# A depthwise convolution on TensorE, from 31 diagonal matrices to four taps by 32 channels in the rows and four groups of 32 output columns

**Profile.** One profiled execution on the slowest core, in us unless ns is written; L12 is line 12 of the kernel. 1 busy time (PEld: TensorE's weight loads), 2 busy tenths in 40 slices (PEclk: granted clock), 3 DMA queues, 4 the chain that ended last, 5 costly groups with the idle time before them and its releaser, 6 DMA issues.

```text
span 3497.1 us, 47880 instructions; the slowest of 8 cores (3463.7 to 3497.1 us)
## 1 busy us (share of the span) xinstructions
PE 3070.4 (88%) x17652; PEld 1494.8 (43%) x17652; DVE 1211.4 (35%) x1945; ACT 753.4 (22%) x1486; POOL 160.8 (5%) x161
## 2 busy tenths in 40 slices
PE   2777769898988669999988899989799999999996
PEld 1444434343433235444544444434444444444442
DVE  3122331434343522222123202121464355346437
ACT  3111233343434401111144310100401100100012
POOL 0000000111111100000000000000000000000000
PEclk9888779999998589999999999999799999999998
DMA  6222424556556442232133344483233444444343
GB/s 157 37 37 37 90 86 65 158 117 161 121 158 127 155 83 38 33 55 33 28 58 49 58 67 71 71 186 52 46 63 68 69 67 73 73 73 72 66 71 123
DMA packets 217711, 284.41 MB, mean 81 GB/s; under 512 B 6816, under 2 KB 170272, under 8 KB 212529
## 3 DMA queue, kind: packets, MB, share of 16 engines
q0 software_dynamic: 167376, 163.65, 31.0%
q1 hardware_dynamic: 50111, 117.70, 10.1%
HBM read 399.64 MB, written 48.74 MB: 128 GB/s over the span
## 4 chain that ended last, share of the span: by engine, by line
PE 78%; DMA 11%; ACT 5%; issue 3%; DVE 2%; DVEq 0%; SPq 0%; ACTq 0%; POOLq 0%
PE bank L613 65%; DMA sg_s<-S 3%; PE tbank L738 3%; PE bank L738 3%; DMA S<-sg_in 3%; PE bank L759 2%; DMA wslot<-w_in 2%; PE tbank L759 2%; DMA wslot<-w_out 1%; DMA p_x<-x_pre 1%; PE bankOS L825 1%; ACT S0b L1205 1%; DMA m_x<-x_main 1%; DMA sct<-sc_in 0%; ACT f_junk L1032 0%
## 5 line engine op out<-in xcount | busy, mean ns | idle before, releaser
L613 PE MATMUL bank<-wslot,fT 128*128 128x512 bf16 (+1 forms) x2304 | 501.3, 379 | 0.0
L613 PE MATMUL bank<-hfT,wslot 128*128 128x512 bf16 (+1 forms) x3072 | 474.9, 318 | 0.8 <-ACT hfT L1057 0.8
L613 PE MATMUL bank<-hT,wslot 128*128 128x512 bf16 (+1 forms) x2560 | 471.2, 345 | 1.7 <-SPq L1838 1.7
L1720 DVE TENSOR_TENSOR x<-bank,x 128x512 f32<-128x512 f32 (+1 forms) x576 | 397.0, 690 | 100.4 <-DVE x L1720 70.6
L613 PEld LDWEIGHTS bank<-wslot,fT 128*128 128x128 bf16 (+1 forms) x2304 | 226.0, 99 | 271.7 <-issue 10.1
L613 PEld LDWEIGHTS bank<-hfT,wslot 128*128 128x128 bf16 x3072 | 231.1, 98 | 246.7 <-issue 6.0
L613 PEld LDWEIGHTS bank<-hT,wslot 128*128 128x128 bf16 x2560 | 218.2, 99 | 242.5 <-issue 10.5
L1338 ACT ACTIVATE xs<-bank 128x512 f32<-128x512 f32 (+1 forms) x192 | 84.1, 471 | 828.6 <-PE bank L613 828.4
L1707 DVE SCALAR_TENSOR_TENSOR fT<-bank,xs 128x512 bf16<-128x512 f32 (+1 forms) x192 | 96.9, 533 | 382.8 <-ACT xs L1338 382.8
L613 PE MATMUL bank<-wslot,hpT 128*128 128x512 bf16 (+1 forms) x1024 | 176.2, 333 | 53.8 <-DMA wslot<-w_in 52.6
L613 PE MATMUL bank<-ub,dg 128*128 128x512 bf16 x992 | 217.1, 378 | 0.0
(11 more groups left out here) (202 smaller groups left out, 2723.5 us busy)
## 6 DMA issues: line engine op xcount, KB each, us to landing
wslot<-w_ff POOLq DMA_DIRECT2D x32, 2048.0 KB, 14.6
wslot<-w_in POOLq DMA_DIRECT2D x20, 2048.0 KB, 17.7
S<-sg_in SPq DMA_DIRECT2D x64, 512.0 KB, 4.0
sg_s<-S SPq DMA_DIRECT2D x64, 512.0 KB, 3.6
wslot<-w_in POOLq DMA_DIRECT2D x28, 1024.0 KB, 13.8
p_x<-x_pre SPq DMA_DIRECT2D x8, 1024.0 KB, 8.9
m_x<-x_main SPq DMA_DIRECT2D x8, 1024.0 KB, 4.9
wslot<-w_o_gla POOLq DMA_DIRECT2D x4, 2048.0 KB, 14.9
```

Source lines behind the costliest of these rows:

```text
L613: ins = e.matmul(out, lhsT=l, rhs=r, start=(i == 0), stop=(i == n - 1))
L1720: e.tensor_tensor(out=x1[tb][0:T, cg * 512:(cg + 1) * 512], in0=pbank[B.of[key]][0:T, :], in1=x1[tb][0:T, cg * 512:(cg + 1) * 512], op=ALU ...
```

**Timings so far.**

- time, median of 3 runs: 3507.7 us (3491.98 to 3825.83)
- profiled execution: its time / span of its slowest core: 3498.87 us / 3497.1 us
- TensorE busy with matmuls: 3070.4 us (88%)
- VectorE / ScalarE / GpSimd busy: 1211.4 us (35%) / 753.4 us (22%) / 160.8 us (5%)
- chain that ended last: TensorE 78%, DMA 11%, ScalarE 5%, issue 3%, VectorE 2%
- matmuls with dg and ub, 128x512, x992: 217.1 us
- granted TensorE clock, mean of the slowest core: 0.934 of full speed

**Task.**

```python
u = glu_a * jax.nn.sigmoid(glu_b)                 # (B, T, 2048), two slices of h @ w_in
u_ext = jnp.concatenate([s_conv, u], axis=1)      # 30 earlier rows ahead
c = lax.conv_general_dilated(u_ext, w_dw[:, None, :], window_strides=(1,), padding='VALID',
                             dimension_numbers=('NWC', 'WIO', 'NWC'),
                             feature_group_count=CONV_CHANNELS) + b_dw     # 31 taps, one channel at a time
c = layernorm(c, g_ln, b_ln)
y_b = jax.nn.silu(c) @ w_pw2
```

**Patch.** Four taps share one matmul. A tile u4 holds, for one group of 32 channels, u shifted by 0, 1, 2 and 3 tokens in its four quarters of 32 partitions; SyncE makes it with 16 DMAs per chunk (32 partitions by 1,600 elements of 2 bytes each), from ub to one of two u4 tiles. The weights dg are 32 matrices of 128x32 per chunk. Each matmul has 128 rows and writes 32 PSUM partitions, and eight of them (4 taps each, the 32nd tap is zero) make one group of 32 channels: 32 matmuls per block in place of 31. The samples' history and tokens now lie in ub behind the prompt's. The convolution of a chunk is moved behind the GLU matmuls of the next chunk.

```diff
-            ring(("conv", cc, g), rda)   # banks: conv of a chunk, behind ut of the same chunk
+        if cc:
+            for g in range(3):
+                ring(("conv", cc - 1, g), rda)
+        ring(("ut", cc), rda)
...
     def pe_conv(e):
+        def taps(cc):
+            e.wait_ge(*dg_ok.at(cc))
+            e.wait_ge(*ld_u4[cc % 2].at(cc))
+            for g in range(3):
+                key = ("conv", cc, g)
+                free(e, key)
+                bk = pbank[B.of[key]]
+                for k in range(8):
+                    for j in range(4):
+                        lhsT = dg[cc % 2][:, j * 8 + k, :]
+                        if g < 2:
+                            c0 = 2 + g * 512 + 4 * k
+                            ins = e.matmul(bk[32 * j:32 * j + 32, :], lhsT=lhsT, rhs=u4[cc % 2][:, j, c0:c0 + 512],
+                                           start=(k == 0), stop=(k == 7))
+                        else:
+                            rhs = u4[cc % 2][:, j, 1056:1600].rearrange("p (s t) -> p s t", t=34)[:, :, 4 * k:4 * k + 4]
+                            ins = e.matmul(bk[32 * j:32 * j + 32, 0:64].rearrange("p (s t) -> p s t", t=4), lhsT=lhsT, rhs=rhs,
+                                           start=(k == 0), stop=(k == 7))
+                ins.then_inc(mm.sem, 1)
...
+            if cc:
+                taps(cc - 1)
             e.wait_ge(*u_ok.at((cc, "smp")))
             key = ("ut", cc)
...
-            e.wait_ge(*dg_ok.at(cc))
-            for g in range(2):
-                key = ("conv", cc, g)
-                free(e, key)
-                group(e, key, pbank[B.of[key]],
-                      [(dg[cc % 2][:, w, :], ub[cc % 2][:, 2 + w + g * 512:2 + w + g * 512 + 512]) for w in range(31)])
-            e.wait_ge(*u_ok.at((cc, "ue")))
-            key = ("conv", cc, 2)
-            free(e, key)
-            group(e, key, pbank[B.of[key]][:, 0:64].rearrange("p (s t) -> p s t", t=4),
-                  [(dg[cc % 2][:, w, :], ue[:, :, w:w + 4]) for w in range(31)])
+        taps(15)
...
     def dve_conv(e):
-            in1 = bass.AP(wv.tensor, wv.offset, [list(wv.ap[0]), [1, 31], [0, 128]])
+            in1 = bass.AP(wv.tensor, wv.offset, [list(wv.ap[0]), [1, 32], [0, 32]])
...
     def sp_program(e):
+        for cc in range(16):
+            e.wait_ge(*u_ok.at((cc, "ue")))
+            if cc >= 2:
+                e.wait_ge(*mm.at(("conv", cc - 2, 2)))
+            for j in range(4):
+                for r in range(4):
+                    e.dma_start(out=u4[cc % 2][32 * r:32 * r + 32, j, :],
+                                in_=ub[cc % 2][32 * j:32 * j + 32, r:r + 1600]).then_inc(ld_u4[cc % 2].sem, 16)
+            if cc < 14:
+                hist(cc + 2)
```

More of the change, by code:

```diff
@@ L18 @@
     0, 128, 256, 384, 512, 576, 640, 704, 720, 736, 738)
-CW = 866
+K_ID32 = 866
+CW = 898
 TG = ((0, 512), (512, 512), (1024, 64))
@@ L86, in build_program @@
     w_o_gla = din("w_o_gla", [D, D])
-    wdw_t = din("wdw_t", [128, 16, 31])
+    wdw_t = din("wdw_t", [128, 16, 4, 8])
     vec_t = din("vec_t", [128, 48])
@@ L131, in build_program @@
     cst = at("cst", AC, (CW,), F32)
[L132 to L141, removed]
+    ident_b = at("ident_b", AC + 3616, (128,), BF16)
+    onesm_b = at("onesm_b", AC + 3872, (128,), BF16)
+    w_a2b = at("w_a2b", AC + 4128, (1024,), F32)
+    ggn_b = at("ggn_b", AC + 8224, (512,), F32)
+    walr = at("walr", AC + 10272, (16, 16), BF16)
+    eps_t = at("eps_t", AC + 10784, (1,), F32)
+    one_t = at("one_t", AC + 10816, (1,), F32)
+    vecT = at("vecT", AC + 10848, (48,), F32)
+    wdwT = at("wdwT", AC + 11040, (16, 4, 8), F32)
+    hp_tail = at("hp_tail", AC + 13088, (16, 32), BF16)
     ident_f = cst[:, K_ID:K_ID + 128]
+    id32 = cst[:, K_ID32:K_ID32 + 32]
     mask = cst[:, K_MASK:K_MASK + 128]
@@ L179, in build_program @@
     qk, vv = [], []
-    for i, (o_qk, o_vv) in enumerate(((R3 + 4352, R3 + 13568), (R3 + 21760, AC + 13920))):
+    for i, (o_qk, o_vv) in enumerate(((R3 + 4352, R3 + 13568), (R3 + 21760, AC + 14112))):
         qk.append(at("qk%d" % i, o_qk, (9, 512), BF16))
@@ L208, in build_program @@
     cb = at("cb", R3, (16, NT), BF16)
[L209 to L216, removed]
+    u4 = [at("u4_%d" % i, R4 + i * 12800, (4, 1600), BF16) for i in range(2)]
+    ub = several("ub", R4 + 25600, 2, (1604,), BF16)
+    sg = [at("sg0", R4 + 32064, (512,), F32), at("sg1", R5 + 16384, (512,), F32)]
+    sgS = at("sgS", R4 + 34112, (96,), F32)
+    usm = at("usm", AC + 10272, (64,), F32)
+    u32 = at("u32", AC + 10528, (32,), F32)
+    dg = several("dg", AC + 14112, 2, (32, 32), BF16)
+    sct = several("sct", AC + 18208, 2, (4, 128), F32)
     utm = at("utm", R5, (D,), F32)
@@ L271, in build_program @@
     dg_ok = Tally(nc, "s_dve_diag")
+    ld_u4 = [Tally(nc, "s_ld_taps%d" % i, 16) for i in range(2)]
+    ub_z = Tally(nc, "s_dve_pad_zero")
     ld_sct = [Tally(nc, "s_ld_sct%d" % i, 16) for i in range(2)]
@@ L454, in build_program @@
         ring(("sb_", cc), rda)
+        if cc:
+            for g in range(3):
+                ring(("conv", cc - 1, g), rda)
         ring(("ut", cc), rda)
-        for g in range(3):
-            ring(("conv", cc, g), rda)
+    for g in range(3):
+        ring(("conv", 15, g), rda)
     first = []
@@ L578, in build_program @@
         sct_z.plan(i)
+        ub_z.plan(i)
     st_sc.plan("old")
@@ L581, in build_program @@
         dg_ok.plan(cc)
+        for _ in range(16):
+            ld_u4[cc % 2].plan(cc)
         ld_sct[cc % 2].plan(cc)
@@ L1254, in act_conv, with taps @@
     def act_conv(e):
+        def taps(cc):
+            for g in range(3):
+                c0, n = TG[g]
+                key = ("conv", cc, g)
+                e.wait_ge(*mm.at(key))
+                e.activation(out=cb[:, cc, c0:c0 + n], in_=pbank[B.of[key]][:, 0:n], func=AF.Identity,
+                             bias=vecT[:, cc:cc + 1]).then_inc(rda.sem, 1)
         for cc in range(16):
@@ L1607, in dve_conv @@
             e.memset(sct[i], 0.0).then_inc(sct_z.sem, 1)
+            e.memset(ub[i][:, 1600:1604], 0.0).then_inc(ub_z.sem, 1)
         for cc in range(16):
-            in0 = bass.AP(ident_b.tensor, ident_b.offset, [list(ident_b.ap[0]), [0, 31], [1, 128]])
-            wv = wdwT[:, cc, :]
-            in1 = bass.AP(wv.tensor, wv.offset, [list(wv.ap[0]), [1, 31], [0, 128]])
+            in0 = bass.AP(id32.tensor, id32.offset, [list(id32.ap[0]), [0, 32], [1, 32]])
+            wv = wdwT[:, cc]
+            in1 = bass.AP(wv.tensor, wv.offset, [list(wv.ap[0]), [1, 32], [0, 32]])
             if cc >= 2:
@@ L1616, in dve_conv @@
             e.wait_ge(*mm.at(key))
-            if cc:
-                e.wait_ge(*mm.at(("conv", cc - 1, 2)))
+            if cc >= 2:
+                e.wait_ge(*ld_u4[cc % 2].at(cc - 2))
+            ue = ub[cc % 2][:, 1056:1600].rearrange("p (s t) -> p s t", t=34)
             for s4 in range(4):
@@ L1808, in sp_program, with hist @@
         e.dma_start(out=sc_s[:, 0:26, :], in_=sc_in[:, 4:30, :]).then_inc(st_sc.sem, 16)
-        for cc in range(16):
+        def hist(cc):
             if cc < 2:
@@ L1814, in sp_program @@
             e.dma_start(out=sct[cc % 2][0:120, :, :], in_=sc_v[:, :, cc * 128:(cc + 1) * 128]).then_inc(ld_sct[cc % 2].sem, 16)
+        hist(0)
+        hist(1)
+        e.wait_ge(*ub_z.at(1))
+        for cc in range(16):
+            e.wait_ge(*u_ok.at((cc, "ue")))
+            if cc >= 2:
+                e.wait_ge(*mm.at(("conv", cc - 2, 2)))
[5 more added lines that the diff above has]
+                hist(cc + 2)
         e.wait_ge(*rda.at(("ut", 15)))
@@ L1897, in _consts @@
     c[:, K_ONESM:K_ONESM + 128] = 1.0 / 2048
+    c[:, K_ID32:K_ID32 + 32] = np.tile(np.eye(32, dtype=np.float32), (4, 1))
     return c
@@ L1913 @@
                                                  f(b_ln)[0].reshape(16, 128)], axis=0).T)
-    wdw_t = np.ascontiguousarray(f(w_dw)[0].reshape(31, 16, 128).transpose(2, 1, 0))
+    wdw_t = np.zeros((8, 4, 16, 4, 32), np.float32)
+    wdw_t.reshape(32, D)[0:31] = f(w_dw)[0]
+    wdw_t = np.ascontiguousarray(wdw_t.transpose(1, 4, 2, 3, 0)).reshape(128, 16, 4, 8)
     shared = {
```

**After the run.** The edit saved 5.0% of the run time.

The changed kernel takes 3322 to 3329 us where the kernel before takes 3492 to 3508 us: a ratio of 0.950 (95% interval 0.945 to 0.956), 5% faster, some 170 us. In some executions of either kernel the cores of one die run at a lower granted clock and end some per cent later; they are left out of all comparisons here, and where the one profiled execution of a run was such, the cores of the other die are compared.

What follows compares the result with a forecast made beforehand. The prediction took TensorE to bound the convolution stage. Its terms summed as 3498 - 144 (taps) - 17 (wait for u) + 13 (last copies) = 3350 us, set at 3360 for collisions with weight loads, range 3330 to 3445.

Steps and rivals of the forecast that it cites:

- the cost of the taps: Convolution of a chunk on TensorE: from 15.0 us to 6 us, 9 us less, 144 us in all.
- collisions: Collisions with the weight loads: the forecast was set at 3360 us where the terms summed to 3350.
- the wait ahead of the transposes: TensorE's wait for u, 1.07 us a chunk, disappears behind the moved convolution matmuls: 17 us less.
- the end of the stage: Behind the last chunk the new copies are not hidden: about 13 us stand open.
- What bounds the stage: Convolution stage: TensorE bounds it, its matmuls following each other without a gap, with DMA mostly idle.
- The four groups at once: Four 32-column groups of a step run at once: a block costs 1.75 us, a chunk 4.9 us.
- imperfect overlap: Allowance in a chunk's convolution on TensorE: 6 us taken instead of 4.9 us.
- the samples' taps: Samples' matmuls in the convolution: stay at 0.045 us per instruction, 1.4 us a chunk.
- The copies: New DMAs, 1.64 MB a chunk: 6 us on all engines, 22 us on four; hidden except behind the last chunk.
- The ways to slower: Groups do not overlap, or weight loads serialize with matmuls, plus the copies' tail; slower by over 2% had chance 0.08.
- No overlap of the groups: Convolution matmuls of the four column groups run one after another, with the copies' tail added: about 3515 us.
- Weight loads in series with the matmuls: Convolution weight loads, 97 ns each, 96 per chunk, add 9 us a chunk; near 3600 us together with no overlap.

**Why the prediction was wrong about the size, and right about the mechanism.**

**The time.** 3360 us was forecast with a range from 3330; measured were 3322 to 3329. The way and the mechanism held. The step that failed is the cost of the taps, put at 6 us a chunk and measured at 4.1: it makes 30 of the 34 us between the forecast and the sum below. The 10 us for collisions did not occur, and the wait ahead of the transposes (1 us) and the end of the stage (5 us) went the other way.

**What bounds the stage** was right: TensorE, but for about 1 us of waiting a chunk before the change, and without a gap after it (busy 119.95 of 120 us in the middle of the stage).

**The four groups at once: the term that failed.** For four groups that run fully at once the prediction worked out 4.9 us a chunk and then took 6 "for imperfect overlap". The runs show 4.1 us. A tap of 512 columns costs 0.057 us in a stream where a full one costs 0.219, 3.8 of the possible 4 times: 64 of them take 3.65 us against 3.5 with full overlap, so there was little to allow for. And the samples' taps had been held at 0.045 us each, 1.4 us a chunk, as if that were the price of an instruction; in four groups they cost 0.0146, 0.47 us a chunk. So the saving was 16 x (15.0 - 4.1) = 174 us, not 144. Even with its 4.9 us the prediction's terms add up to 3498 - 162 - 17 + 13 = 3332 us, near the lower end of its range: the range had no room for the samples' taps to overlap.

This saving is the main cause of the gain, and the overlap is shown by order alone: with the same matmuls, weights and copies, but each group's 24 matmuls of a chunk in a row, a tap cost 0.226 us and the kernel took 3489.45 us, practically the time of the kernel before (3498.43 and 3502.94 us beside it). With eight matmuls of a group in a row a tap cost 0.127 us, and the kernel took 65 us more than with the groups in turn.

The Trainium skill (TensorE: Matmul & The Clock Gate, Packing small matmuls) gives 2.38 times for three column tiles of 512 columns; here four gave 3.8 times in a long stream.

**The wait ahead of the transposes.** Forecast 17 us. The part of the period that is not taps fell from 32.15 - 15.0 = 17.2 to 20.3 - 4.1 = 16.2 us, about 1.0 a chunk, so 16 us. The move alone, put into the kernel before, gave about 25 us, a ratio of 0.993 (0.991 to 0.995).

**The copies.** That they hide was right, and it hangs on the move: with the new taps directly behind their own chunk's transposes TensorE waited 14.3 us in each chunk, the granted clock fell behind each wait, and the kernel took 3603.22 us, slower than before. The prediction asked how fast the engines could move 1.64 MB (6 to 22 us); what was seen is that SyncE issues 16 copies in about 10 us, and the last lands 2 to 6 us after its issue.

**The end of the stage.** Forecast 13 us open, a figure without a working. In TensorE's own time it was 17.6 us: it waited 14.10 us for the last copies, 2.0 us went to the lower clock (5.68 instead of 3.64 us) and the wait at the barrier was 1.5 us longer (2.29 instead of 0.80). The prediction did not see what ends the stage: the stores of the new convolution state. SyncE issues them behind the copies, and the next stage begins when the last of them has landed, more than 2 us after TensorE's last tap. Without the copies of 14 chunks, those of the last among them, the kernel still took 3319 to 3325 us, since TensorE then waited 11.72 us at the barrier for those stores.

**Collisions.** Forecast 10 us, measured none on TensorE: the DMA engines were 82% in use from 1,400 to 1,520 us, and TensorE lost 0.05 us there. The transfers did slow each other: a weight load landed 18.6 us after its issue (11.2 in the kernel before, 14.0 without the copies of 14 chunks), and still came in time.

**The sum**, corrected: 3498 - 174 - 16 + 18 = 3326 us, within the measured 3322 to 3329.

**The ways to slower.** The prediction named two. No overlap of the groups did not occur in the order that the change uses; with each group outermost it did, and cost almost exactly the gain. Weight loads in series with the matmuls did not occur either: 384 loads of 95 ns took 9.5 us of busy time, under matmuls that followed each other without a gap. The two prices were added up wrongly: by the prediction's own terms no overlap gives 3498 + 7 - 17 + 13 = 3501 us (3511 with the 10 for collisions), not 3515, and 16 x 9.3 = 149 us of loads on top give about 3650, not "near 3600".

**What to carry to other kernels.**

A matmul with 32 output columns costs as much time as one with 128 unless others run beside it (0.226 us against 0.219 here), and the order decides that: take the four column groups in turn, matmul by matmul, not group by group, and the stream goes nearly four times as fast (0.057 us). Data that must be rearranged for it was free here only with a whole piece of other TensorE work between its making and its use; without that piece TensorE waited 14.3 us a chunk. And when a stage's last piece of work is made shorter, look at what else ended under its cover: here 4 us of taps no longer hid the stores that the barrier waits for, and the copies had been put in front of those stores in the same queue.

**What the hardware showed that was not expected.**

- **Matmuls on different column groups overlap only when they stand close together in the order.** Groups overlapped fully when taken in turn (0.057 us a tap), by about half with 8 matmuls of a group in a row (0.127) and hardly with 24 in a row (0.226). A reach of some three to four matmuls would give the middle number, and with 24 in a row the first tap of a new group started just before the last three matmuls ahead of it. That depth is worked out from these two orders and was not tried by itself.
- **Small matmuls profit too.** 64-column taps cost 0.045 us with 128 output columns, 0.0146 in four groups taken in turn, 0.039 with eight matmuls of a group in a row.
- **Weight loads of equal rows overlap with matmuls.** All taps use all 128 rows and differ in their columns only; loads of 95 ns were issued every 57 ns on average, lay over each other (384 of them in 9.5 us), and the stream of matmuls had no gaps. The Trainium skill (TensorE: Matmul & The Clock Gate, Packing small matmuls) says that a weight load overlaps with matmuls in flight only where their row groups differ; these rows do not bear that out, and the measurement decides.
- **The clock falls behind a wait.** Behind 14.10 us without matmuls the granted clock stood at 0.50 for the first 4 us of taps, which then took 5.68 us instead of 3.64. Here the wait at the barrier hid these 2.0 us; with the taps directly behind their own copies the clock fell in every chunk.
